# Output gates of the full attention projected between its units, units of six key tiles by 256 queries, and a second bank for the query transposes

**Profile.** The page is one execution under the profiler, slowest core; times in us unless marked ns, Lnnn a source line. Parts: engine busy times, 40 slices in busy tenths (PEclk is TensorE's granted clock), DMA queues, the critical chain, the costliest instruction groups (busy, mean ns, idle before and its releaser), DMA issues.

```text
span 2421.7 us, 57715 instructions; the slowest of 8 cores (2410.8 to 2421.7 us)
## 1 busy us (share of the span) xinstructions
PE 2218.5 (92%) x20964; PEld 1683.4 (70%) x20964; DVE 1019.3 (42%) x2275; ACT 1444.1 (60%) x3053; POOL 457.5 (19%) x713
## 2 busy tenths in 40 slices
PE   4698999799999899999999997999998898999999
PEld 3587887655555677666666666888887755776688
DVE  4555555588777640000000014435455466602222
ACT  3353534588887446999999972125445464449800
POOL 0000000067777740000000000000000057600000
PEclk9999999999999999999999999999999999999999
DMA  7553441467666233333333339842212131110066
GB/s 195 143 98 69 86 74 35 144 227 242 237 239 234 52 59 69 71 71 71 70 62 63 71 83 265 266 122 87 71 41 73 62 108 62 63 62 1 9 183 193
DMA packets 77334, 268.34 MB, mean 111 GB/s; under 512 B 8960, under 2 KB 54272, under 8 KB 54400
## 3 DMA queue, kind: packets, MB, share of 16 engines
q0 software_dynamic: 12336, 117.48, 22.1%
q1 hardware_dynamic: 46288, 130.38, 16.3%
q10 hardware_dynamic: 18432, 16.79, 2.0%
HBM read 324.42 MB, written 50.33 MB: 155 GB/s over the span
## 4 chain that ended last, share of the span: by engine, by line
PE 45%; ACT 25%; DMA 12%; issue 10%; DVE 7%; POOL 1%; DVEq 0%; ACTq 0%; SPq 0%; POOLq 0%
ACT PT L703 20%; PE psB L922 19%; PE psA L922 18%; DMA xf<-xall 5%; ACT xb L659 3%; PE psA L897 2%; DVE xb L736 2%; DMA xres<-xloc_p 2%; PE psA L938 2%; DMA xf<-xloc_p 2%; PE psB L929 1%; DMA ws<-w_grp 1%; DMA y<-ysb 1%; PE psA L950 1%; DVE qt L818 1%
## 5 line engine op out<-in xcount | busy, mean ns | idle before, releaser
L703 ACT ACTIVATE PT<-psA,negc 128x1536 bf16<-128x1536 f32 x448 | 619.3, 1513 | 3.1 <-PE psA L962 1.4
L922 PE MATMUL psB<-ws,xnT 128*128 128x256 bf16 x3584 | 435.9, 276 | 35.3 <-DVE VBE L796 32.4
L922 PE MATMUL psA<-ws,xnT 128*128 128x256 bf16 x3584 | 432.1, 274 | 3.3 <-DVE VBE L796 0.8
L975 PEld LDWEIGHTS psB<-VAE,PT 128*128 128x128 bf16 (+1 forms) x5248 | 329.5, 97 | 121.9 <-issue 27.9
L922 PEld LDWEIGHTS psB<-ws,xnT 128*128 128x128 bf16 x3584 | 345.3, 99 | 81.1 <-issue 38.9
L975 PE MATMUL psB<-VAE,PT 128*128 128x129 bf16 (+1 forms) x5248 | 374.7, 220 | 5.9 <-DVE OE L864 5.5
L922 PEld LDWEIGHTS psA<-ws,xnT 128*128 128x128 bf16 x3584 | 344.1, 98 | 50.9 <-issue 10.2
L962 PE MATMUL psA<-QTA,KAT 128*128 128x512 bf16 (+1 forms) x1312 | 359.2, 379 | 6.5 <-ACT PT L703 5.4
L864 DVE COPY OE<-psB 128x516 f32<-128x516 f32 x32 | 22.3, 696 | 676.4 <-PE psB L975 676.4
L676 ACT ACTIVATE junk<-wk 128x128 bf16<-128x128 f32 x612 | 184.0, 301 | 194.7 <-DVE wk L793 186.0
L659 ACT ACTIVATE xb<-xf 128x2048 bf16<-128x2048 f32 x94 | 179.5, 1910 | 158.6 <-PE psA L897 38.4
(11 more groups left out here) (96 smaller groups left out, 2558.4 us busy)
## 6 DMA issues: line engine op xcount, KB each, us to landing
xf<-xall SPq DMA_DIRECT2D x64, 1024.0 KB, 5.5
ws<-wbf POOLq DMA_DIRECT2D x39, 1024.0 KB, 5.2
wbf<-w_grp POOLq DMA_DIRECT2D x32, 1024.0 KB, 8.3
ws<-w_grp POOLq DMA_DIRECT2D x25, 1024.0 KB, 8.3
y<-ysb ACTq DMA_DIRECT2D x128, 128.0 KB, 4.9
xf<-xloc_p SPq DMA_DIRECT2D x14, 1024.0 KB, 6.1
xf<-xloc_s SPq DMA_DIRECT2D x10, 1024.0 KB, 10.3
rope<-rope_p SPq DMA_DIRECT2D x65, 128.0 KB, 5.4
```

Of the source, the lines that this page charges most:

```text
L703: ins = ACTE.activation(out=PT[p][:, 0:512 * n].rearrange("p (a n) -> p a n", a=n), in_=psA[:, 3 * tri:3 * tri + n, :], func=ACT.Exp, bias ...
L922: ins = PE.matmul(proj_bank(pu)[:, 0:n], lhsT=lhs, rhs=w[:, c, :], start=(c == 0), stop=(c == 15))
L975: ins = PE.matmul(pso(j), lhsT=pt[:m, i * 512 + j * 128:i * 512 + (j + 1) * 128], rhs=VAE[:m, vpos(s, c), g, 0:129], start=(s["u"] == 0 an ...
```

**Timings so far.**

| | before |
|---|---|
| median of 3 runs | 2437.43 us (2432.44, 2437.43, 2617.44) |
| profiled execution, own time | 2422.75 us |
| its span, slowest core | 2421.7 us |
| PE / ACT / DVE / POOL busy | 92% / 60% / 42% / 19% |
| full attention of p, from 934 us | 8 heads x 2 x 22 units = 352 units |
| full attention of s, from 2160 us | 8 heads x 2 x 6 units = 96 units |

**Computes.**

```python
u = rms_norm(h, norm_w) @ w_in
qa, ka, va, za, qb, kb, vb, zb = split(u)          # za: 1024 columns, gate of the A heads
qa = rope(rms_norm(qa, q_norm_a)); ka = rope(rms_norm(ka, k_norm_a))
ya = global_gqa(qa, ka, va) * silu(za)             # 8 query heads on 2 key heads, softmax over all tokens
yb = neighbourhood_attention(rms_norm(qb), rms_norm(kb), vb, rpb) * silu(zb)
y  = concatenate([ya, yb]) @ w_out
return h + y
```

**Modification.**

- `aattn`: a unit is six key tiles by 256 queries: six score matmuls of 256 columns, one exp of 128x1536, 12 value matmuls. p has 8 x 4 x 11 = 352 units, s has 8 x 4 x 3 = 96. The sums over values of a chunk of queries take bank 1 of `psB` alone, and there are 64 chunks (32 for each of p and s) where there were 32.
- Gates: `aproj` projects only 4 of the 32. The other 28 are projected inside `aattn`, one per chunk, into bank 0 of `psB`: 2 matmuls after each of the first 8 units of a chunk in p, 8 after each of the first 2 in s. Their silu is exp on ScalarE, then add, reciprocal and product on VectorE.
- `aproj`: transposes of queries alternate between two banks, the scaling of the query tables and the first three ticks are issued before the end of `kvphase`.
- The beginning of p: the norms advance by half ticks, one tick of `bproj` to each (before: two to a whole tick), and the copies of the window values (`VBE`) of that first projection go to ScalarE.

```diff
     def aproj(seq):
-        P.add("qrope", {"tag": seq["tag"]}, gq=1)
         for what, g in (("qk", G_QA), ("z", G_ZA)):
-            for hp in range(4):
+            for hp in range(4 if what == "qk" else 1):
-                for j in range(8):
+                for j in range(8 if what == "qk" else 4):
...
     def aattn(seq):
-            for qc in range(2):
-                for u in range(nk // 3 + 1):
-                    units.append({..., "cs": list(range(3 * u, min(3 * u + 3, nk + 1))), ...})
+            for qc in range(4):
+                for u in range(nk // 6 + 1):
+                    units.append({..., "cs": list(range(6 * u, min(6 * u + 6, nk + 1))), ...})
+        step = 2 if nk == 64 else 8
+        def gate(it, c0):
+            if it["first"] and c0 == 0:
+                it["grp"]["w"] = next_w(it["grp"]["g"])
+            it.update(w=it["grp"]["w"], xT=xT[it["slot"]], c0=c0, c1=c0 + step)
+            if it["c1"] < 16:
+                P.add("zp", it)
+                return
+            P.add("zp", it, proj=1)
+            P.add("ze", it, ze=1)
+            P.add("zg", it, za=2, ev1=1)
         for n, _ in enumerate(pipe(units, [(0, score), (2, apv)])):
+            u = n % (nk // 6 + 1)
+            if n // (nk // 6 + 1) < len(gates) and u * step < 16:
+                gate(gates[n // (nk // 6 + 1)], u * step)
...
     def norms(seq, ticks=1):
-        if ticks == 1:
-            yield from pipe(items, [(0, load), (3, tr), (3, trev), (2, sc), (1, sq)])
+        if ticks == 2:
+            spread = [it if n == 0 else {} for it in items for n in range(ticks)]
+            yield from pipe(spread, [(6, tr), (6, trev), (5, sc), (3, sq), (0, load)])
...
         battn(seq, 3, gen, 17, 0)
+        queries = aproj(seq)
+        ticks = seq["nk"] + 8
+        for i in range(17, ticks):
+            next(gen)
+            if i == 19:
+                P.add("qrope", {"tag": seq["tag"]}, gq=1)
+            if i >= ticks - 3:
+                next(queries)
...
-        psT = psB[:, 1, :].bitcast(BF16)
+        def psT(s):
+            return (psA[:, 4, :] if s["dst"] == "QTA" and s["j"] % 2 == 0 else psB[:, 1, :]).bitcast(BF16)
         def pso(j):
-            return psB[:, j // 2, (j % 2) * 256:(j % 2) * 256 + 129]
+            return psB[:, 1, j * 256:j * 256 + 129]
...
+                elif kind == "ev" and s.get("on_act"):
+                    ACTE.copy(out=VBE[s["hp"] % 2][:, s["slot"], :, 0:128], in_=heads(proj_bank(s["pu"])[:, 0:256])).then_inc(sem[f"ev{s['pu']}"], 1)
...
+                elif kind == "ze":
+                    ACTE.activation(out=ET[:], in_=proj_bank(1)[:, 0:256], func=ACT.Exp, scale=-1.0).then_inc(sem["ze"], 1)
...
+                elif kind == "zg":
+                    DVE.tensor_scalar(out=ET[:], in0=ET[:], scalar1=1.0, scalar2=None, op0=ALU.add).then_inc(sem["za"], 1)
+                    DVE.reciprocal(out=ET[:], in_=ET[:]).then_inc(sem["za"], 1)
+                    DVE.tensor_tensor(out=OGA[:, s["j"], s["hp"] * 256:(s["hp"] + 1) * 256], in0=ET[:], in1=proj_bank(1)[:, 0:256], op=ALU.mult).then_inc(sem["ev1"], 1)
...
                 elif kind == "qtr":
-                    pe.wait_ge("tcp", at("tcp"))
+                    pe.wait_ge("tcp", s["k"] - 1 if s["dst"] == "QTA" else s["k"])
```

More of the change, by code:

```diff
@@ L204, in bproj @@
                 items.append({"dst": name, "slot": slot, "grp": grp, "first": i == 0, "hp": hp, "j": i if name[0] in "QZ" else slot,
-                              "what": {"K": "qk", "Q": "qk", "V": "v", "Z": "z"}[name[0]], "g": {"K": 3, "Q": 2}.get(name[0], 0) if name[0] in "KQ" else None,
+                              "on_act": by_tile and name == "VBE", "what": {"K": "qk", "Q": "qk", "V": "v", "Z": "z"}[name[0]], "g": {"K": 3, "Q": 2}.get(name[0], 0) if name[0] in "KQ" else None,
                               "sc_free": free["sc"][hp % 2], "pv_free": free["pv"][hp % 2], "xtr_free": free["xtr"][hp % 2]})
@@ L281, in aproj @@
     def aproj(seq):
-        P.add("qrope", {"tag": seq["tag"]}, gq=1)
         items = []
         for what, g in (("qk", G_QA), ("z", G_ZA)):
-            for hp in range(4):
+            for hp in range(4 if what == "qk" else 1):
                 grp = {"g": g + hp}
-                for j in range(8):
+                for j in range(8 if what == "qk" else 4):
+                    if what == "z":
+                        first_z = grp
                     items.append({"dst": "QTA" if what == "qk" else "ZGA", "slot": seq["own"] + j, "j": j, "grp": grp, "first": j == 0, "hp": hp,
                                   "what": what, "g": 0, "tag": seq["tag"], "rope": False})
+        seq["z0"] = first_z
         yield from pipe(items, [(4, qtr), (0, pj), (1, ev), (3, qtok), (1, kst), (4, qcp)])
@@ L296, in aattn @@
         for h in range(8):
-            for qc in range(2):
-                for u in range(nk // 3 + 1):
-                    units.append({"h": h, "qc": qc, "u": u, "cs": list(range(3 * u, min(3 * u + 3, nk + 1))), "nk": nk, "end": u == nk // 3, **begin})
+            for qc in range(4):
+                for u in range(nk // 6 + 1):
+                    units.append({"h": h, "qc": qc, "u": u, "cs": list(range(6 * u, min(6 * u + 6, nk + 1))), "nk": nk, "end": u == nk // 6, **begin})
+        gates = []
+        for hp in range(4):
+            grp = seq["z0"] if hp == 0 else {"g": G_ZA + hp}
+            gates += [{"slot": seq["own"] + j, "j": j, "hp": hp, "grp": grp, "first": hp > 0 and j == 0} for j in range(4 if hp == 0 else 0, 8)]
+        step = 2 if nk == 64 else 8
[7 more added lines that the diff above has]
+            P.add("zp", it, proj=1)
+            it["proj"] = P.get("proj")
+            P.add("ze", it, ze=1)
+            P.add("zg", it, za=2, ev1=1)
         def score(it):
@@ L355, in make_plan @@
         if p:
-            for i, _ in enumerate(norms(seq)):
-                if i == 6:
+            for i, _ in enumerate(norms(seq, 2)):
+                if i == 12:
                     P.add("rpb", {}, dcr=16)
-                if i == 8:
+                if i == 16:
                     issue()
@@ L362, in make_plan @@
                     hold[0] = False
-                if i >= 4:
-                    next(gen)
+                if i >= 8:
                     next(gen)
@@ L384, in make_plan @@
         battn(seq, 3, gen, 17, 0)
+        queries = aproj(seq)
[6 more added lines that the diff above has]
+                next(queries)
         for _ in gen:
             pass
-        for _ in aproj(seq):
+        for _ in queries:
             pass
+        aattn(seq)
         marks["aproj"] = P.get("proj")
-        aattn(seq)
         if seq["tag"] == "p":
@@ L487, in build_program @@
         PTB3 = [place(f"PTB3_{i}", [128, 768], BF16, o_r + 9728 + 1536 * i) for i in range(3)]
-        OE = [place(f"OE{i}", [128, 2, 2, 129], F32, o_g + 2112 * i) for i in range(2)]
+        OE = [place(f"OE{i}", [128, 2, 129], F32, o_g + 1056 * i) for i in range(2)]
+        ET = place("ET", [128, 256], F32, o_g + 2112)
         xres = [place(f"xres{i}", [128, 256], F32, o_g + 4224 + 1024 * i) for i in range(4)]
@@ L494, in build_program @@
         psB = es.enter_context(nc.psum_tensor("psB", [128, 2, 512], F32))
-        names = ["dcast", "dcr", "sh", "wsc", "dqr", "gq", "dc", "dcp", "ini", "iniA", "dwk", "xst", "xb", "xtr", "pr0", "pr1", "tx0", "tx1", "proj", "ev0", "ev1", "vev", "qst", "qp", "qr",
+        names = ["ze", "za", "dcast", "dcr", "sh", "wsc", "dqr", "gq", "dc", "dcp", "ini", "iniA", "dwk", "xst", "xb", "xtr", "pr0", "pr1", "tx0", "tx1", "proj", "ev0", "ev1", "vev", "qst", "qp", "qr",
                  "qt", "ttr", "tcp", "sc", "bex", "pv", "rl", "og", "asc", "oev"]
@@ L519, in pair_f, with tri @@
             return psA[:, 2 * p:2 * p + 2, :].rearrange("p a n -> p (a n)")
-        psT = psB[:, 1, :].bitcast(BF16)
+        def psT(s):
+            return (psA[:, 4, :] if s["dst"] == "QTA" and s["j"] % 2 == 0 else psB[:, 1, :]).bitcast(BF16)
         psOB = psA[:, 4, 0:129]
         def pso(j):
-            return psB[:, j // 2, (j % 2) * 256:(j % 2) * 256 + 129]
+            return psB[:, 1, j * 256:j * 256 + 129]
+        def tri(p):
+            return psA[:, 3 * p:3 * p + 3, :].rearrange("p a n -> p (a n)")
         def heads(t):
@@ L663, in act_program @@
                     ACTE.activation(out=st[i][:, 2:3], in_=st[i][:, 1:2], func=ACT.Exp, scale=-0.5).then_inc(sem["xst"], 1)
+                elif kind == "ev" and s.get("on_act"):
+                    ac.wait_ge("proj", s["proj"])
+                    ac.wait_ge("pv", s["pv_free"])
+                    ACTE.copy(out=VBE[s["hp"] % 2][:, s["slot"], :, 0:128], in_=heads(proj_bank(s["pu"])[:, 0:256])).then_inc(sem[f"ev{s['pu']}"], 1)
                 elif kind == "kev":
@@ L701, in act_program @@
                     ac.wait_ge("xtr", at("xtr"))
-                    tri, n = s["tri"], len(s["cs"]) - s["end"]
```

(58 more changed lines are left out.)

**Effect.** The edit cost 3.3% of the run time.

| | before | after |
|---|---|---|
| median | 2434.93 us | 2514.33 us (2512.89 to 2516.2, 4 runs) |
| ratio | | 1.033, 95% interval 1.031 to 1.035 |
| span of the profiled execution | 2421.7 us | 2515.2 us |

A forecast was written before the change was run, and what follows sets the result against it. ScalarE was taken to bound the full attention before the change, TensorE that of p after it. Gains of 23 + 10 - 6 + 14 + 4 = 45 us, of 2437, gave 2392 us, range 2370 to 2422.

The forecast's parts named there:

- the term for s: Attention of s: TensorE's 119 us plus 48 of gates make 167 against 135; 16 of 48 left, 10 taken as gain.
- waits at chunk ends: Attention of p and s: chunk ends come twice as often with one bank for the sums; 6 us taken off the gain.
- The way to the other side: Attention: six narrow score matmuls stream worse, TensorE 1.5 us a unit, growth 110 us or more, 2440 us; slower by over 2%: 0.04.
- The attention of p: With gates inside, TensorE bounds p: 1.53 us per unit with two gate matmuls, 521 us against 496; 23 of 48 us left.
- Gates off the old path: Gate stages of p and s: 28 gates each vanish at 1.70 us a gate, 48 us each, 96 in all.
- Queries and beginning: Query projections: second bank and earlier start return 6 to 8 us in each of p and s, 14 together; beginning of p: 4.

**Why the prediction was wrong.**

It forecast 2392 us (range 2370 to 2422), a gain of 45 us; measured were 2514.33 and a loss of 79. The range missed, and so did the sign.

- **The main cause.** Each chunk of queries in the sample attention begins with value matmuls that wait for the last VectorE operation of the gate just projected, though they write another PSUM bank. This wait idles TensorE for 81 us, 28 times 2.9 us, and with these pauses the granted clock falls to 0.84 over the stage, which costs 40 us more. With the one wait removed the kernel went from 2514.3 to 2415.6 us, and the attention of s from 310.4 to 211.5. That is 99 us and not 121, because 21 us came back as a wait of the next gate's matmuls, which do need the bank.
- **The sum of the 170 us.** 81 us of wait; 40 us of clock (with the reciprocal cut to two columns the wait shrank by 44 us but the stage by 84.5, at clock 0.99); 46 us of TensorE's work and chunk ends (186.6 against 140.4 with neither wait nor long reciprocal). Together 167.
- **The step that failed** is the term for s: of the 48 us of gates taken out of the way, 10 should be left as a gain. It came out as a loss of 121 (170 us longer, 49 us of gates saved). The term added up TensorE's work, 167 us against 135 before, took 6 us more off the total for waits at chunk ends, where one bank holds the sums, and otherwise supposed that the engines would overlap. The work was nearly right: with neither wait nor long reciprocal the stage took 186.6 us, 46 more than before, where 38 were forecast. The overlap was not. It never followed the order of the plan: gate complete at unit two of three, exp on ScalarE, three operations on VectorE, and then the `ev1` wait at the next chunk's first unit. In s that chain is the rhythm of the stage. The same wait costs nothing in p, where five units lie between the gate's end and the wait, and in s none.
- **The reciprocal was not priced.** In f32, 128x256, it takes 1.75 us, the addition in front of it 0.29. Cut to two columns, with the wait left in, it alone brought the kernel from 2514.3 to 2427.3 us, so either of the two, the stale wait or the long chain, taken away alone returns more than the whole loss. The Trainium skill (VectorE: DVE Perf Modes, "First, the fixed hardware budget") says that reciprocal is an iterative divide with a repeat count of 8; the trace agrees in kind, at six times the addition's time.
- **The way to the other side was the wrong one.** It named narrow score matmuls that stream poorly, 1.5 us a unit. Measured: six narrow ones pass in 0.65 us, as three wide ones did, and with the units of six tiles but the gates of s before its attention, that attention took 142.0 us, against 140.4 with wide units. The wait for the gate stood nowhere in the forecast, and 0.04 was given to slower.
- **The clock was left out.** In one chunk of the attention of s, six score matmuls of 256 columns passed behind the pause in 1.28 us, 0.213 each, which is the level of 1.2 GHz; the eight gate matmuls of 256 columns later in the same chunk passed in 0.87, 0.109 each, which is the level of 2.4 GHz. The Trainium skill (TensorE: Matmul & The Clock Gate, "Wait — 56ns, not 53.3ns?") gives a start-to-start time of columns divided by 1.2 GHz at the low level, and of columns divided by 2.4 GHz plus about 2.5 ns at the high one; an estimate for 256 columns from it is 213 and 109 ns. The trace agrees with both. The clock did not fall with load: with no wait and no long reciprocal, TensorE worked without a gap at 1.00.
- **The attention of p was nearly right.** Forecast: 25 us longer, bound by TensorE at 1.53 us for a unit with gate matmuls. Measured: 34.3 us longer (the forecast's 6 us for waits at chunk ends, in p and s together, cover a part of the difference), and the timeline of the kernel after has such a unit every 1.55 us:

```profile
1051.41 0.84 PE L1038 MATMUL psB<-VAE,PT 128*128 128x129 bf16 x12
1052.04 0.15 PEld L1025 LDWEIGHTS psB<-ws,xnT 128*128 128x128 bf16 x2
...
1052.31 0.82 PE L1016 MATMUL psA<-QTA,KAT 128*128 128x256 bf16 x6
...
1052.96 0.84 PE L1038 MATMUL psB<-VAE,PT 128*128 128x129 bf16 x12
```

- **Gates off the old path: right.** The stages that lost them, from the start to the attention of p and from there to that of s, are 62.4 and 50.4 us shorter, 49 of it each time the gates: 16 gate matmuls take 1.74 to 1.75 us in the kernel before (2155.30 to 2157.05 are the last), not the forecast's 1.70, which came from a count in a short window.
- **Queries and beginning: the sum about right, its parts not.** Beyond the gates 13.4 us went in the first stage and 1.4 in the second, 15 together where 18 were forecast (14 for the queries of p and s, 4 for the beginning). The beginning gave 8.5 us, twice the forecast: the first window scores came at 150.7 us instead of 159.2. The queries gave the other 6, less than half. That the two misses nearly cancel is luck. The first copy of a query transpose to the last took 68.0 us before (815.2 to 883.2) and 67.9 after (801.9 to 869.8), and in s 66.4 and 66.9: with the second bank the pace of the queries is the same, and what they gave fits the earlier start. No run took the second bank out alone.

Of the change's parts, those outside the attention of s are worth keeping: with p's gates inside and s's gates where they were, the kernel took 2395.0 us against 2431.1. Whether a gate of s that alternates between two banks, or a shorter chain for its silu, would beat that was not tried. Little is left for it: with the chain's wait and the long reciprocal both gone the kernel took 2389.0 us, in one run, only 6 less. Without waits the gates of s cost 45 us inside its attention (186.6 against 142.0 us), where in front of it they cost 48: TensorE has little free time there.

**What to carry to other kernels.**

When work is moved into the free time of an engine, adding up busy times gives only a lower bound: follow each wait of the new order once around its loop, in every stage with its own number of units, because a chain that eleven units hide is laid bare by three. When a buffer changes its owner, go through all waits that were written for the old owner; a stale one does the result no harm, is silent, and here it cost 99 us. Look at TensorE's granted clock beside every pause: here 81 us of pauses cost 40 us more.

**What the runs showed of the hardware that was not expected.**

- The clock did not fall in proportion to the pauses. Pauses of 2.9 us in chunks of 10.2 us: 0.84 over the stage. Pauses of 1.3 us in each chunk: 0.99. Pauses of 0.7 us (only the stale wait removed), or none: 1.00. The low level cost 40 us in 310.
- A reciprocal of 128x256 in f32 takes 1.75 us on VectorE, of 128x2 0.17 us; the addition of the same 128x256 takes 0.29.
- Score matmuls of 256 columns with a weight load each keep the pace of those with 512: six pass in 0.65 us (1052.31 to 1052.96), and three wide ones took 0.64. The weight loads added nothing to that.
